# Keys, queries and compressed scores between gate products, and a later place for a pair's probabilities, in one decoder layer

### What does this kernel compute?

```python
def nsa_attend(q_rot, q_raw, q_pos, k_cmp, v_cmp, cmp_end, ks_blk, vs_blk, cover, k_win, v_win, win_pos, gate):
    ...
    s = jnp.einsum('bqgrd,bcgd->bgrqc', qc, k_cmp) * scale
    p_cmp, _ = masked_softmax(s, cmp_end[None, :] <= q_pos[:, None])
    o_cmp = jnp.einsum('bgrqc,bcgd->bqgrd', p_cmp.astype(v_cmp.dtype), v_cmp)
    imp = jnp.einsum('bgrqc,cn->bgqn', p_cmp, cover)
    ...
    s = jnp.einsum('bqgrd,bgqnkd->bgrqnk', qr, ks) * scale
    ...
    o_sel = jnp.einsum('bgrqk,bgqkd->bqgrd', p_sel.astype(vs.dtype),
                       vs.reshape(b, NSA_KV_HEADS, tq, SEL_TOPN * SEL_BLOCK, d))
    s = jnp.einsum('bqgrd,bkgd->bgrqk', qr, k_win) * scale
    ...
    o_win = jnp.einsum('bgrqk,bkgd->bqgrd', p_win.astype(v_win.dtype), v_win)
    gt = gate.reshape(b, tq, NSA_KV_HEADS, NSA_REP, 3)
    o = gt[..., 0:1] * o_cmp + gt[..., 1:2] * o_sel + gt[..., 2:3] * o_win
```

### What does the change do?

In `finish_rows`, after gate chunk 9, TensorE transposes NSA's keys; after chunks 10 to 13 it transposes the queries of one pair each, raw and rotated; after chunk 14 it computes the compressed scores. VectorE and ScalarE copy the results out in the same block, VectorE also does the compressed scores' maxima and differences, and GpSimd clears their place. All of that leaves `prompt_nsa`. ScalarE's wait for the last gate stores moves from the end of `finish_rows` to the end of `prompt_nsa`. In `sample_nsa` the units p and c of the pairs 0 and 1 move from behind a sequence's last unit to behind the next sequence's first one; those of the pairs 2 and 3 keep their places.

```diff
 def finish_rows(...)
+        PAIRS = NH // 2
+        K_TURNED = 2 * KD - 3 - PAIRS
...
+            nq = [self.acc[:, 0:2, :], self.acc[:, 2:4, :]]
+            cmp_scores = nq[1].rearrange("p h (u c) -> p h u c", c=32)[:, :, :, 0:n - 1]
...
+                    def turn_k():
+                        pe.wait_ge(s_rot[0], 2 * (NT + 1) + CREDIT)
+                        pe.nop(nofuse=True)
+                        pe.wait_ge(s_out, 2)
+                        for j, c in enumerate((C_KS, C_KW)):
+                            for t in range(NT):
+                                ins = pe.transpose(nq[0][:, j, t * P:(t + 1) * P], rows[:, t, c:c + KVD], self.ident[:, :])
+                        ins.then_inc(s_kt, 2)
+
+                    def turn_q(c):
+                        if c == 1:
+                            pe.wait_ge(s_k[0], 1)
+                            pe.wait_ge(s_k[1], 1)
+                        if c >= 2:
+                            pe.wait_ge(s_qc[0], c - 1)
+                            pe.wait_ge(s_qc[1], c - 1)
+                        for j, from_rows in enumerate((rows, qrot)):
+                            for t in range(NT):
+                                ins = pe.transpose(nq[(c + 1) % 2][:, j, t * P:(t + 1) * P], from_rows[:, t, c * P:(c + 1) * P], self.ident[:, :])
+                        ins.then_inc(s_qt, 1)
+
+                    def compressed_scores():
+                        pe.wait_ge(s_kc, 1)
+                        pe.wait_ge(s_qc[0], PAIRS)
+                        pe.wait_ge(s_qc[1], PAIRS - 1)
...
                     for m in range(7, 2 * KD):
                         merge_gate(m)
+                        if m == K_TURNED:
+                            turn_k()
+                        if m - K_TURNED - 1 in range(PAIRS):
+                            turn_q(m - K_TURNED - 1)
+                        if m == 2 * KD - 2:
+                            compressed_scores()
...
                     for m in range(5, 2 * KD):
                         merge_sigmoid(m)
-                    for j in range(2):
-                        act.wait_ge(s_mst[j], 16 * KD)
+                        if m == K_TURNED:
+                            act.wait_ge(s_kt, 2)
+                            for g in range(KVH):
+                                for hh in range(2):
+                                    ins = act.copy(kT[hh * HD:(hh + 1) * HD, g, 1, :], nq[0][g * HD:(g + 1) * HD, 1, :])
+                            ins.then_inc(s_k[1], 1)
+                        if m - K_TURNED - 1 in range(PAIRS):
+                            c = m - K_TURNED - 1
+                            act.wait_ge(s_qt, c + 1)
+                            act.copy(qT_rot[:, c, :], nq[(c + 1) % 2][:, 1, :]).then_inc(s_qc[1], 1)
...
                     for t in range(2, NT + 1):
                         rotate_dil(t)
-                        split_merge_w(2 * t + 4)
-                        split_merge_w(2 * t + 5)
+                        for m in (2 * t + 4, 2 * t + 5):
+                            split_merge_w(m)
+                            if m == K_TURNED + MERGE_RING:
+                                copy_k()
+                            if m == K_TURNED + MERGE_RING + 1:
+                                copy_q(0)
                     for m in range(14, 2 * KD):
                         split_merge_w(m)
+                        copy_q(m - K_TURNED - MERGE_RING - 1)
+                    dve.wait_ge(s_out, 1)
+                    copy_cmp_k()
+                    copy_q(PAIRS - 1)
+                    compressed_differences()
...
+                    pool.wait_ge(s_h, 2)
+                    pool.memset(cx[:, :, :, :], 0.0).then_inc(s_z, 1)

 def prompt_nsa(...)
...
-                    for j, c in enumerate((C_KS, C_KW)):
-                        for t in range(NT):
-                            ins = pe.transpose(S[1][:, j, t * P:(t + 1) * P], rows[:, t, c:c + KVD], self.ident[:, :])
-                        ins.then_inc(s_kt, 1)
-                    for c in range(PAIRS):
-                        turn_q(c)
                     for k in range(-4, N):
                         if k + 4 < N:
                             scores(k + 4)
-                        if k == -3:
-                            compressed_scores()
...
+                    for j in range(2):
+                        act.wait_ge(self.s_mst[j], 16 * KD)
...
-                        if k == -2:
-                            compressed_differences()

 def sample_nsa(...)
-            if n % 2 == 1 and n > 1:
-                add("p", n // 2 - 1, 0)
-                add("c", n // 2 - 1, 0)
-        add("p", PAIRS - 1, 0)
-        add("c", PAIRS - 1, 0)
+                if j == 0 and n % 2 == 0 and n >= 4:
+                    add("p", n // 2 - 2, 0)
+                    add("c", n // 2 - 2, 0)
+        for p in (PAIRS - 2, PAIRS - 1):
+            add("p", p, 0)
+            add("c", p, 0)
```

More of the change, by code:

```diff
@@ L434, in split_merge_w, with nsa_places @@
         rest_part(dve, self.merge_w_rest[:, q], self.merge_w[:, q], self.merge_w_upper[:, q]).then_inc(self.s_ms, 1)
+    def nsa_places(self):
+        at, PAIRS, NC = self.nc.sbuf_base, NH // 2, NCH_P - 1
+        self.nsa_kT = self.nc.alloc_sbuf_tensor_at("pn_kT", [P, KVH, 2, TP], F32, offset=at)
+        self.nsa_qT_rot = self.nc.alloc_sbuf_tensor_at("pn_qT_rot", [P, PAIRS, TP], F32, offset=at + 4 * KVH * 2 * TP)
     def finish_rows(self, rows, qrot, src, kcT, vc, hT, hT_rest, sg):
@@ L441, in finish_rows @@
         n = NCH_P
+        PAIRS = NH // 2
+        K_TURNED = 2 * KD - 3 - PAIRS
         with ExitStack() as s:
             ra = self.sb(s, "rot_products", [P, 2, 4, 3 * 8 * HALF])
+            xT_at = self.nc.sbuf_base
             xT = self.sb(s, "pc_xT", [P, 2, 8, KVH, n])
             hid = self.sb(s, "pc_hidden", [P, 2, KVH, n])
+            assert self.nc.sbuf_base % 32 == 0
+            qT_raw = self.nsa_qT_raw = self.sb(s, "pn_qT_raw", [P, PAIRS, TP])
+            kc = self.sb(s, "pn_cmp_kT", [P, KVH, n - 1])
+            cst = self.sb(s, "pn_cmp_max", [P, 2, PAIRS * NT])
+            self.nsa_cx_at = xT_at
+            cx = self.nsa_cx = self.nc.alloc_sbuf_tensor_at("pn_cmp_exp", [P, 2, PAIRS * NT, 32], F32, offset=xT_at)
+            kT, qT_rot = self.nsa_kT, self.nsa_qT_rot
             tp = [self.acc[:, j, :] for j in range(2)]
@@ L451, in finish_rows @@
             s_kv, s_out = self.sem("pc_compressed"), self.sem("pc_compressed_copied")
-            s_qc = self.lsem("q_copied")
+            s_qr = self.lsem("q_copied")
             s_gt = self.lsem("gates_ready")
@@ L456, in finish_rows @@
             mg = [self.acc[:, 5 + j, :] for j in range(3)]
+            nq = [self.acc[:, 0:2, :], self.acc[:, 2:4, :]]
+            cmp_scores = nq[1].rearrange("p h (u c) -> p h u c", c=32)[:, :, :, 0:n - 1]
+            s_kt, s_qt = self.sem("pn_k_transposed"), self.sem("pn_q_transposed")
+            s_k = [self.sem(f"pn_kT{j}_copied") for j in range(2)]
+            s_qc = [self.sem("pn_qT_raw_copied"), self.sem("pn_qT_rot_copied")]
+            s_kc, s_z = self.sem("pn_cmp_kT_copied"), self.sem("pn_cmp_exp_zeroed")
+            s_cs, s_cd = self.sem("pn_cmp_scores_ready"), self.sem("pn_cmp_differences_ready")
+            s_nc = self.sem("pn_cmp_dve_chain")
             s_ms = self.s_ms
@@ L459, in finish_rows @@
             s_sg = self.sem("merge_gate_half_ready")
-            s_mst = [self.sem(f"merge_gates_stored{j}") for j in range(2)]
+            s_mst = self.s_mst = [self.sem(f"merge_gates_stored{j}") for j in range(2)]
             s_src = self.sem("compressor_source_copied")
@@ new lines, in compressed_scores @@
+                    def compressed_scores():
+                        pe.wait_ge(s_kc, 1)
+                        pe.wait_ge(s_qc[0], PAIRS)
+                        pe.wait_ge(s_qc[1], PAIRS - 1)
+                        for c in range(PAIRS):
+                            CS = [nq[1][:, hh, c * P:(c + 1) * P] for hh in range(2)]
+                            for hh in range(2):
+                                pe.matmul(CS[hh], self.ident_b[:, :], self.mask("cmp"), start=True, stop=False)
+                            for i in range(NT):
+                                for hh in range(2):
+                                    r = slice(hh * HD, (hh + 1) * HD)
+                                    ins = pe.matmul(CS[hh][:, 32 * i:32 * i + n - 1], qT_raw[r, c, i * P:(i + 1) * P],
+                                                    kc[r, c // 2, :], start=False, stop=i == NT - 1)
+                        ins.then_inc(s_cs, 1)
@@ L568, in _ @@
                     for t in range(NT + 1):
-                        act.copy(qrot[:ROWS[t], t, :], rows[:ROWS[t], t, 0:QD]).then_inc(s_qc, 1)
+                        act.copy(qrot[:ROWS[t], t, :], rows[:ROWS[t], t, 0:QD]).then_inc(s_qr, 1)
                     for t in range(NT + 1):
@@ L631, in _, with copy_k, copy_q, copy_cmp_k @@
```

(69 more changed lines are left out.)

### Where does the old version spend its time?

The page is one execution under the profiler, slowest core; times in us unless marked ns, Lnnn a source line. Parts: engine busy times, 40 slices in busy tenths (PEclk is TensorE's granted clock), DMA queues, the critical chain, the costliest instruction groups (busy, mean ns, idle before and its releaser), DMA issues. The chain is left out here.

```text
span 1122.6 us, 20626 instructions
## 1 busy us (share of the span) xinstructions
PE 1027.3 (92%) x8408; PEld 770.3 (69%) x8408; DVE 478.7 (43%) x993; ACT 310.2 (28%) x678; POOL 148.2 (13%) x188
## 2 busy tenths in 40 slices
PE   6999999999889999897998989999998999789685
PEld 6999999899856667776987878775555433233232
DVE  6443324324257755544575857544226111010105
ACT  4100000211146643333565555501111111110103
POOL 0170000600015530000110000000001121110200
PEclk9999999999969999798999999999997999898999
DMA  8757861679364846686455434359726999999966
GB/s 260 244 221 297 300 239 42 174 254 354 95 221 150 298 146 198 196 276 242 175 202 226 150 152 150 119 188 337 310 75 252 379 424 423 424 424 425 423 258 251
DMA packets 100367, 279.92 MB, mean 249 GB/s; under 512 B 17764, under 2 KB 73984, under 8 KB 88896
## 3 DMA queue, kind: packets, MB, share of 16 engines
q1 hardware_dynamic: 90240, 229.57, 55.6%
q0 software_dynamic: 6976, 42.48, 9.9%
q10 hardware_dynamic: 3072, 6.75, 1.6%
HBM read 264.52 MB, written 69.53 MB: 298 GB/s over the span
## 5 line engine op out<-in xcount | busy, mean ns | idle before, releaser
L3134 PE MATMUL ex_up_ps<-ex_w_up,ex_hT 128*64 128x512 f32 x512 | 123.3, 637 | 27.1 <-DMA ex_w_up<-in_expert_w_up 25.9
L125 PE MATMUL proj_acc<-w_in_upper,hT_upper 128*128 128x328 f32 x352 | 112.3, 319 | 2.7 <-DVE hT_rest L119 2.3
L127 PE MATMUL proj_acc<-w_in_upper,hT_rest 128*128 128x328 f32 x352 | 110.5, 314 | 0.0
L3134 PEld LDWEIGHTS ex_up_ps<-ex_w_up,ex_hT 128*64 128x64 f32 x512 | 41.3, 146 | 97.7 <-issue 87.5
L126 PE MATMUL proj_acc<-w_in_rest,hT_upper 128*128 128x328 f32 x252 | 79.8, 317 | 0.0
L125 PE MATMUL sn_hp<-sn_xT,cmp_w_upper 128*128 128x256 f32 x256 | 76.6, 299 | 0.0
L125 PE MATMUL proj_acc<-hT_upper,merge_w_upper 128*128 128x272 f32 x256 | 74.3, 290 | 1.3 <-ACT qT_dil L564 1.3
L126 PE MATMUL proj_acc<-hT_rest,merge_w_upper 128*128 128x272 f32 x256 | 73.6, 288 | 0.0
L127 PE MATMUL proj_acc<-hT_upper,merge_w_rest 128*128 128x272 f32 x256 | 73.5, 287 | 0.0
L126 PE MATMUL sn_hp<-sn_xT,cmp_w_upper 128*128 128x256 f32 x256 | 73.2, 286 | 0.0
L127 PE MATMUL sn_hp<-sn_xT,cmp_w_rest 128*128 128x256 f32 x256 | 73.2, 286 | 0.0
(11 more groups left out here) (537 smaller groups left out, 1962.7 us busy)
## 6 DMA issues: line engine op xcount, KB each, us to landing
ex_w_up<-in_expert_w_up SPq DMA_DIRECT2D x30, 2048.0 KB, 30.2
ex_w_down<-in_expert_w_down SPq DMA_DIRECT2D x32, 1024.0 KB, 34.8
out_dil_sample<-in_cache_dil_w SPq DMA_DIRECT2D x16, 1022.0 KB, 9.1
out_dil_sample<-in_cache_dil_w SPq DMA_DIRECT2D x4, 4088.0 KB, 15.8
w_in_chunk<-in_w_in SPq DMA_DIRECT2D x10, 1312.0 KB, 5.9
merge_w<-in_w_in SPq DMA_DIRECT2D x16, 512.0 KB, 6.5
sd_kv_g<-in_cache_dil_w SPq DMA_DIRECT2D x16, 512.0 KB, 6.8
rows<-in_cache_dil_w SPq DMA_DIRECT2D x16, 512.0 KB, 7.0
```

What stands on the lines that cost most here:

```text
L125: pe.matmul(out, a[0], b[0], start=first, stop=False)
L127: return pe.matmul(out, a[1], b[0], start=False, stop=last)
L3134: ins = pe.matmul(up_ps[r, q, :], hT[:, q, c, r], wu[slot][:, u, c, :], start=c == 0, stop=c == KD - 1)
```

### How long did it take before?

| what | value |
|---|---|
| median of three runs | 1125.28 us |
| the profiled execution: its time, its span | 1124.47 us, 1122.6 us |
| granted TensorE clock, mean | 0.956 |
| busy: PE, DVE, ACT, POOL | 1027.3, 478.7, 310.2, 148.2 us |
| share of the chain that ended last: DMA, PE, DVE | 12%, 11%, 1% |
| DMA, mean over the span | 249 GB/s |

### Did it help?

Change in run time: -1.2%.

The kernel takes 1112.28 us (median of four runs, 1109.33 to 1113.35) against 1125.39 us before in the same comparison: a ratio of 0.9877 (95% interval 0.9852 to 0.9902), 13.1 us faster. The prediction was 1114.5 us, with 1,109.5 to 1,119.

A forecast was written before the change was run, and what follows sets the result against it. The prediction took TensorE's waits at the start of the prompt's NSA and in the sample stage as what the edits shorten: gains of 7 and 4 us, giving 1,114.5 us, between 1,109.5 and 1,119.

The forecast's parts named there:

- the sample stage: Paged sample stage: two of four pairs move, cutting TensorE's waits for exponentials and arranged rows; 2 us each, 4 together.
- The start of NSA: Last gate product to third unit's scores: 13.8 us instead of 19.3, plus 1.5 counted for VectorE's work; gain 7 us.
- the stop between the blocks: Barrier at the start of the prompt's NSA stage, without the wait for the gates' store: about 1.5 us, from 3.03.
- The half microsecond of waiting for the key copies: In the gates' stretch: TensorE's wait for key copies, half a microsecond counted within the 10 us of lengthening.
- Later stages: Stages behind the moved work: said only to shift, with no gain or loss of their own.
- The strongest way to no gain: Gate stretch: VectorE's copies, behind the weight splits, hold TensorE up and the dropped waits come back; about 1,126 us.

The follow-up runs named there:

- the first comparison: NSA's part alone and the sample's part alone, each measured against the kernel before: 1119.48 us (12 runs) and 1113.21 us (5 runs).

### Why was the prediction right?

The change makes the kernel 13.1 us faster (1125.39 to 1112.28); the prediction was 10.8. Both gains have the causes that it named. In the sample stage TensorE no longer stands still where the probabilities of two pairs were transposed before their exponentials were ready: two waits of together 2.95 us are gone at each of the two pairs. At the start of the prompt's NSA the transposes and the compressed scores are already done, so the third unit's scores follow the last gate product after 3.8 us and no longer after 19.4 (the prediction had 19.3), while the gates' stretch is only 10.6 us longer; and VectorE's maxima and differences of the compressed scores no longer stand ahead of that unit's exponentials. The total came out closer than its larger error: of the 7 us foreseen for NSA the traces show about 6, of the 4 for the sample 8.3. That the errors have opposite signs is luck.

- The start of NSA was said to gain 7 us: the moved work lengthens the gates' stretch by 10 us, the stop between the blocks shrinks to 1.5, and the third unit's scores follow 2.3 us behind. Measured in the trace: 10.6, 1.25 and 2.3 us, and NSA's values come 7.1 us earlier. The 10.6 hold 1.7 us that were not foreseen: behind the compressed scores the granted clock stands at half for 3.4 us in the last gate chunk. A second trace of the same kernel has no such stretch. The half microsecond of waiting for the key copies, foreseen on the other side, did not show in these two. With this part alone the kernel took 1119.48 against 1125.15 us, 5.7 us less. Counted from the start of the compressor's last product, the last of NSA's values come after 161.5 to 163.4 us in three traces with the old order there, and after 154.8 to 157.2 in three with the new one (158.4 with the compressed scores put back, 160.5 with the store's wait put back).
- The gain was not the compressed scores' alone, as their 7 us at the head of NSA might suggest. Back in NSA, with the transposes still moved, they delay the third unit's exponentials by only 2.4 us: TensorE has to compute them in either place, and VectorE's 2.6 us behind them are what stands in that kernel's trace ahead of these exponentials. The transposes and the shorter stop give the other 4.3 us. In whole times this kernel (1111.78 us) cannot be told from the change.
- The stop was said to shrink because the wait for the gates' store leaves the end of the block. With that wait alone put back it grows from 1.25 to 3.06 us, so the store is worth 1.8 us of it; the time of that kernel (1112.1 us) does not show it. The Trainium skill's page "DMA: Bandwidth & Descriptors" (section "Anatomy of one DMA") puts the fixed cost of a DMA, most of it the receipt of the write, at about 2.0 us, for transfers that GpSimd issues. The store here is issued by ScalarE, and in the trace with the wait put back it takes 2.1 us from issue to landing, the moving of its 272 KB included; no run here has the fixed cost by itself.
- The sample stage was said to gain 2 us for each of two pairs, 4 together. This is the term that was mis-sized. The stretch from the first to the last sequence's scores shrank from 162.8 us to 154.5, by 8.3. In five other traces with the two pairs' units moved, whatever stood in NSA, it took 154.3 to 155.4, and with NSA's part alone 163.3. Of the 8.3 us 5.9 are the two waits of each pair, 1.5 us for the exponentials and 1.45 for the rows that VectorE arranges; both went entirely, and the prediction counted 2 of these 2.95 us for each pair. About 1.7 us more are a stretch of 3.4 us at half clock behind the wait at the second pair, which only the traces with the old order have; 0.7 us have no named cause.
- Later stages were said only to shift. Between the last of these scores and the end of the span the trace is as long as before (415.9 us before, 416.0 after).
- The strongest way to no gain, copies on VectorE that hold TensorE up between the gate products, did not come about: no such wait is among TensorE's after the change, and only the trace with the store's wait put back has one, of 0.6 us.

What stays open is how the two parts add. Alone they gave 6.1 and 10.4 us over all runs, together 12.5. Part of the gap goes with the granted clock, which was lower in the runs of the kernel before (0.953 against 0.957 in the mean); at one clock the estimate is 3.7 and 8.9 us alone and 11.1 together. The traces have about 6 us for NSA and about 8 for the sample stage in whichever company. Single runs of one kernel lie 6 to 10 us apart, so a loss of 1 or 2 us when both are made is neither shown nor excluded.

### What carries over to other kernels?

Where an engine that sets the time waits for a chain on other engines (maxima, exponentials, transposes) in an ordered list of work, put the dependent item one unit further on and count the whole of each wait that ends there, and of the wait behind it for what the delayed engine should have prepared. Moving work from a stage's empty head into a dense stretch before it gains only what stood idle around it, since the work itself lengthens the dense stretch: here the way from the last gate product to the third unit's scores fell from 19.4 to 3.8 us, and 7.1 us were gained. And a wait for a store that nobody reads soon does not belong ahead of a block's end: here it held the next block up by 1.8 us, too little to be seen in the whole time.

### What did the runs show of the hardware?

The granted clock can fall without a wait of TensorE. After the change TensorE computes the compressed scores between gate products, four groups of sixteen products of 31 columns with a mask ahead of each; the profile has it busy all the time, at the full clock. Right behind them, in the last gate chunk, the granted clock fell to half for 3.4 us. The windows after the change:

```profile
301.00:306.00 5.00, 5.00 (x70) 4.40 (x69) 0.00 (x0) 0.40 (x1) 0.00 (x0) 1.00 0.15 56
306.00:307.00 1.00, 1.00 (x15) 0.96 (x14) 0.13 (x1) 0.00 (x0) 0.00 (x0) 0.89 0.00 0
307.00:308.00 1.00, 1.00 (x6) 1.00 (x6) 1.00 (x1) 0.00 (x0) 0.00 (x0) 0.50 0.06 16
...
310.00:311.00 1.00, 1.00 (x9) 1.00 (x9) 0.00 (x0) 0.00 (x0) 0.00 (x0) 0.91 0.00 0
311.00:314.00 3.00, 3.00 (x26) 3.00 (x26) 0.00 (x0) 0.40 (x1) 0.00 (x0) 1.00 0.00 0
```

Between 307 and 310 us the profile counts six or seven gate products in each microsecond, and 26 in the three microseconds from 311, at the full clock. The traces with NSA's part alone and with the store's wait put back have such a stretch in the same place (from about 308.5 us). But the second trace of the very same kernel has none; there the scores end at 308.1 us and the clock stays full:

```profile
307.00:308.00 1.00, 1.00 (x18) 0.92 (x16) 0.00 (x0) 0.00 (x0) 0.00 (x0) 1.00 0.00 0
308.00:309.00 1.00, 1.00 (x11) 0.96 (x10) 0.72 (x1) 0.00 (x0) 0.00 (x0) 1.00 0.00 0
...
310.00:311.00 1.00, 1.00 (x10) 1.00 (x10) 0.91 (x1) 0.00 (x0) 0.00 (x0) 1.00 0.00 0
```

With the compressed scores back in NSA the last gate chunks also run at the full clock. So the fall came in three of the four traces that have the short products ahead of the last gate chunk; they do not settle it alone. In the kernel before the clock fell in the midst of the same scores, and stayed at half until 338 us, though TensorE was busy for 10.8 of the 14 us from 323:

```profile
317.00:318.00 1.00, 1.00 (x14) 0.90 (x14) 0.00 (x0) 0.74 (x5) 0.00 (x0) 0.76 2.39 703
318.00:323.00 5.00, 5.00 (x45) 4.49 (x46) 0.00 (x0) 0.00 (x0) 0.00 (x0) 0.50 0.94 350
323.00:337.00 14.00, 10.82 (x44) 5.24 (x45) 10.32 (x26) 5.20 (x16) 3.31 (x4) 0.50 0.43 150
```

The spread of the runs goes with the clock for the most part. Of the 17 runs of the kernel before in the first comparison, the five at a mean granted clock of 0.949 to 0.951 took 1126.71 to 1132.41 us, and the four at 0.956 to 0.958 took 1123.6 to 1125.03. It is no strict rule: of the twelve runs with NSA's part alone the slowest, 1125.89 us, had the lowest clock, 0.949, but the fastest, 1116.9 us, had 0.956 and not the highest, 0.961.
